# Half-array matmuls ordered in turn, a moved exponential and two plain products first, in a three-block kernel on one core

**Trace summary.** How to read it: one execution, slowest core, us unless ns; L and a number is a source line. 1 busy time by engine, 2 the same in 40 slices (tenths; PEclk the granted TensorE clock), 3 DMA queues, 4 the chain that set the end, 5 groups by cost and what they waited for, 6 DMA issues and landing times. The chain is left out here.

```text
span 3411.3 us, 39577 instructions
## 1 busy us (share of the span) xinstructions
PE 3180.0 (93%) x16462; PEld 1831.1 (54%) x16462; DVE 1504.4 (44%) x2407; ACT 708.9 (21%) x1111; POOL 0.2 (0%) x4
## 2 busy tenths in 40 slices
PE   7999999999998899998999988999999999999998
PEld 3476645444445433322323232887546886878875
DVE  2654146613757422212222222545435756475663
ACT  2210132413028100000000001011521332331413
POOL 0000000000000000000000000000000000000000
PEclk9999999999999999999999999999999999999999
DMA  7301035222022489999999999122112211121210
GB/s 267 124 2 51 25 114 189 87 85 94 16 74 77 169 356 427 428 428 427 428 427 428 428 427 376 60 107 79 50 50 74 75 50 67 57 74 50 74 50 25
DMA packets 120306, 588.36 MB, mean 172 GB/s; under 512 B 8896, under 2 KB 11072, under 8 KB 95424
## 3 DMA queue, kind: packets, MB, share of 16 engines
q1 hardware_dynamic: 120128, 585.83, 43.0%
HBM read 583.72 MB, written 2.10 MB: 172 GB/s over the span
## 5 line engine op out<-in xcount | busy, mean ns | idle before, releaser
L467 PE MATMUL ps<-hT,weight_ring 128*128 128x512 f32 x1216 | 536.0, 598 | 8.4 <-PEq L822 4.4
L467 PE MATMUL ps<-work,weight_ring 128*128 128x512 f32 (+1 forms) x944 | 409.4, 586 | 9.0 <-PEq L397 8.0
L467 PEld LDWEIGHTS ps<-hT,weight_ring 128*128 128x128 f32 x1216 | 230.1, 192 | 290.6 <-issue 288.5
L467 PEld LDWEIGHTS ps<-work,weight_ring 128*128 128x128 f32 x944 | 176.8, 192 | 201.4 <-issue 195.6
L328 DVE TENSOR_TENSOR work<-work,ps 128x512 f32<-128x512 f32 x196 | 134.7, 687 | 239.9 <-PE ps L454 235.2
L2412 PE MATMUL ps<-weight_ring,work 128*64 128x512 f32 x928 | 211.1, 598 | 27.2 <-DMA weight_ring<-in_w_up 18.5
L454 PE MATMUL ps<-weight_ring 128*128 128x256 f32 x896 | 202.8, 379 | 0.0
L2545 DVE SCALAR_TENSOR_TENSOR xT<-ps,mod,xT 128x512 f32<-128x512 f32 x128 | 96.1, 751 | 226.0 <-PE ps L2430 223.6
L454 PEld LDWEIGHTS ps<-weight_ring 128*128 128x128 f32 x896 | 169.9, 190 | 24.6 <-issue 1.9
L454 PE MATMUL ps<-hT,weight_ring 128*128 128x256 f32 x704 | 162.5, 387 | 8.1 <-PEq L397 4.2
L454 PE MATMUL ps<-weight_ring,spare_slot 128*128 128x256 f32 x704 | 161.4, 383 | 4.4 <-DVE weight_ring L294 4.4
(11 more groups left out here) (437 smaller groups left out, 4088.0 us busy)
## 6 DMA issues: line engine op xcount, KB each, us to landing
weight_ring<-in_w_up SPq DMA_DIRECT2D x31, 2048.0 KB, 38.2
weight_ring<-in_w_down SPq DMA_DIRECT2D x28, 2048.0 KB, 40.3
weight_ring<-in_w_gate SPq DMA_DIRECT2D x27, 2048.0 KB, 40.3
work<-in_w_down SPq DMA_DIRECT2D x26, 2048.0 KB, 40.3
work<-in_w_gate SPq DMA_DIRECT2D x21, 2048.0 KB, 40.3
weight_ring<-in_w_in_odd SPq DMA_DIRECT2D x20, 2048.0 KB, 7.8
weight_ring<-in_w_in SPq DMA_DIRECT2D x17, 2048.0 KB, 9.0
work<-in_w_up SPq DMA_DIRECT2D x17, 2048.0 KB, 36.8
```

Source lines behind the costliest of these rows:

```text
L467: ins = pe.matmul(bank[0:m, 0:f], w[:, k, where:where + m], src[:, k, 0:ntok], start=k == 0, stop=k == kt - 1)
```

**Starting point.**

| what | value |
| --- | --- |
| median of three runs | 3418.85 us (3414.22 to 3422.47) |
| the profiled execution's own time | 3413.04 us |
| its span | 3411.3 us |
| mean granted TensorE clock | 0.983 |
| TensorE busy | 3180.0 us, 93% |
| TensorE weight loads busy | 1831.1 us, 54% |
| VectorE busy | 1504.4 us, 44% |
| ScalarE busy | 708.9 us, 21% |
| one chain step beside output tiles (odd groups 2 to 4) | products 1.71 us, tile 3.70 us; a new step every 5.27 us |
| VectorE in such a step | one eviction and four state operations, 0.69 us each; in some steps a weight sum of 1.22 us |
| VectorE in some steps of the first odd group | besides these two more operations, 1.42 us |

**Reference program.**

```python
# block 1, RWKV time mix: decay and rate from two small products, then a recurrence over tokens
w = jnp.exp(-DECAY_SCALE * jax.nn.sigmoid((w0 + jnp.tanh(wd) @ w_up).astype(jnp.float32)))
a = jax.nn.sigmoid((a0 + ad @ a_up).astype(jnp.float32))
...
    sa = jnp.einsum('bhvk,bhk->bhv', state, nkk_t)
    state = (state * w_t[:, :, None, :]
             + sa[..., None] * b_t[:, :, None, :]
             + v_t[..., None] * k_t[:, :, None, :])
    y_t = jnp.einsum('bhvk,bhk->bhv', state, r_t)
```

**Change tried.** Half-array matmuls are reordered in four places so that consecutive calls use different halves (grams and outputs of the RWKV block, its decay and rate products, the chain of the odd layer); waits, banks and the order of the sigmoids follow. The even layer's first block does products 1 and 2 first. The odd layer's first exponentials stand one tile earlier, ahead of the next sigmoids.

```diff
+PLAIN_FIRST = (1, 2, 6, 7, 5, 3, 4)
-def seven_tiles(ch, tiles, b, natural, dst, before=None):
+def seven_tiles(ch, tiles, b, natural, dst, before=None, plain_first=False):
...
-        a(act.copy(d11, ps.rearrange("p (m t) -> p m t", m=2)), sig)
+        a(act.copy(d11, ps.rearrange("p (m t) -> p m t", m=2)), None if plain_first else sig)
+        if plain_first:
+            a(act.copy(d12, ps.rearrange("p (m t) -> p m t", m=2)), sig)
...
-    for p in PRODUCTS:
+    if plain_first:
+        evictions[2], evictions[6] = (None, add((d11, d11, ADD), after_copy=True)), (None, add((d12, d12, ADD)))
+    for p in PLAIN_FIRST if plain_first else PRODUCTS:
...
                             if n == normed_from and j == 0 and norm:
                                 norm.wait(pe, k)
+                            if n == normed_from + 1 and j == 0 and norm and kind[1] == 2:
+                                norm.wait(pe, 4 + k)
...
-    def decay_products(pe):
-        pe.wait_ge(aux.sem, aux.at(32))
-        pe.wait_ge(th_ready.sem, th_ready.at(1))
-        for j in range(4):
-            product(pe, ps[:, 4 + j, :], wup[0:64, j * P:(j + 1) * P], th[0:64, :])
-
-    def rate_products(pe):
-        for j in range(4):
-            pe.wait_ge(lora_out.sem, lora_out.at(j + 1))
-            product(pe, ps[:, 4 + j, :], wup[64:128, j * P:(j + 1) * P], lora[64:128, :])
+    def decay_and_rate_products(first):
+        def part(pe):
+            if first == 0:
+                pe.wait_ge(aux.sem, aux.at(32))
+                pe.wait_ge(th_ready.sem, th_ready.at(1))
+            for j in (first, first + 1):
+                bank = 4 + 2 * (j - first)
+                if first:
+                    pe.wait_ge(lora_out.sem, lora_out.at(2 * (j - first) + 2))
+                product(pe, ps[:, bank, :], wup[0:64, j * P:(j + 1) * P], th[0:64, :])
+                product(pe, ps[:, bank + 1, :], wup[64:128, j * P:(j + 1) * P], lora[64:128, :])
+        return part
...
     def pair_grams(j):
         def part(pe):
-            for e in range(2):
-                rows = slice(64 * e, 64 * e + 64)
-                for i, key in enumerate((bT, kdT)):
...
-                    for s in range(4):
-                        cols = slice(s * P, (s + 1) * P)
-                        ins = pe.matmul(ps[:, B0 + 2 * e + i, cols], key[rows, j, cols], rdT[rows, j, cols],
+            for i, key in enumerate((bT, kdT)):
+                if j >= 1:
+                    pe.wait_ge(masked.sem, masked.at(4 * j - 2 + 2 * i))
+                    pe.wait_ge(y_sum.sem, y_sum.at(j))
+                for s in range(4):
+                    cols = slice(s * P, (s + 1) * P)
+                    for e in range(2):
+                        rows = slice(64 * e, 64 * e + 64)
+                        ins = pe.matmul(ps[:, B0 + 2 * i + e, cols], key[rows, j, cols], rdT[rows, j, cols],
                                         start=True, stop=True)
...
-            for e in range(2):
-                rows, hc = slice(64 * e, 64 * e + 64), slice((2 * j + e) * HD, (2 * j + e + 1) * HD)
-                for s in range(4):
-                    cols = slice(s * P, (s + 1) * P)
-                    pe.matmul(ps[rows, bank, cols], u[:, s, hc], mb[2 * e][:, s, :], start=False, stop=False,
-                              skip_group_check=True)
-                    ins = pe.matmul(ps[rows, bank, cols], vN[:, s, hc], mb[2 * e + 1][:, s, :],
-                                    start=False, stop=e == 1 and s == 3, skip_group_check=True)
+            for s in range(4):
+                cols = slice(s * P, (s + 1) * P)
+                for i, rows_of in enumerate((u, vN)):
+                    for e in range(2):
+                        rows, hc = slice(64 * e, 64 * e + 64), slice((2 * j + e) * HD, (2 * j + e + 1) * HD)
+                        ins = pe.matmul(ps[rows, bank, cols], rows_of[:, s, hc], mb[2 * i + e][:, s, :],
+                                        start=False, stop=i == 1 and s == 3, skip_group_check=True)
...
-        seven_tiles(ch, tiles, b, natural, quarters(dst, natural))
+        seven_tiles(ch, tiles, b, natural, quarters(dst, natural), plain_first=b == 0)
...
     def products(i):
         def part(pe):
-            for d in range(2):
-                c = i if d == 0 else 7 - i
-                s, rows = c // 2, slice(64 * (c % 2), 64 * (c % 2) + 64)
-                if i == 0:
-                    pe.wait_ge(natural.sem, natural.at(8))
-                    pe.wait_ge(by_dve.sem, by_dve.at(18))
-                else:
-                    pe.wait_ge(stepped.sem, stepped.at(2 * i - 1 + d))
-                for h in range(4):
-                    cols = slice(h * P, (h + 1) * P)
+            if i == 0:
+                pe.wait_ge(natural.sem, natural.at(8))
+                pe.wait_ge(by_dve.sem, by_dve.at(18))
+            else:
+                pe.wait_ge(stepped.sem, stepped.at(2 * i))
+            for h in range(4):
+                cols = slice(h * P, (h + 1) * P)
+                for d, c in enumerate((i, 7 - i)):
+                    s, rows = c // 2, slice(64 * (c % 2), 64 * (c % 2) + 64)
                     ins = pe.matmul(ps[:, 3 + d, cols], ed[d][rows, s, cols], I[rows, s, cols], start=True, stop=True)
...
-    for where, part in ((tB, log(0)), (tB + 3, exponents(0)), (tI, log(1)), (tI + 2, to_natural(0)), (tI + 3, exponents(1)),
+    for where, part in ((tB, log(0)), (tB + 2, exponents(0)), (tI, log(1)), (tI + 2, to_natural(0)), (tI + 3, exponents(1)),
```

More of the change, by code:

```diff
@@ L985, in tanh, with sigmoids, part @@
         a(act.activation(th[0:64, :], lora[0:64, :], ACT.Tanh), th_ready)
[L987 to L990, removed]
+    def sigmoids(first):
+        def part(a, act):
+            for j in (first, first + 1):
+                for i, (out, bias) in enumerate(((before, "w0"), (key, "a0"))):
+                    a.after(products, 2 * j + i + 1)
+                    a(act.activation(out[:, j, :], ps[:, 4 + 2 * (j - first) + i, :], ACT.Sigmoid, bias=ch.v(bias, j)),
+                      lora_out)
+        return part
     def key_roots(a, act):
@@ L1006, in log_decays @@
         v(dve.memset(keep.rearrange("p (c t) -> p c t", t=64)[:, :, 0:1], 0.0))
-        v.after(lora_out, 4)
+        v.after(lora_out, 7)
         v(dve.tensor_scalar(before, before, -DECAY, None, MUL))
@@ L1046, in rwkv_prepare @@
     beside.add(k_at[0], None, tanh)
-    beside.add(k_at[1], decay_products, lambda a, act: sigmoids(a, act, 0, before, "w0"))
-    beside.add(k_at[2], rate_products, lambda a, act: sigmoids(a, act, 4, key, "a0"), log_decays)
+    beside.add(k_at[1], decay_and_rate_products(0), sigmoids(0))
+    beside.add(k_at[2], decay_and_rate_products(2), sigmoids(2), log_decays)
     beside.add(k_at[3], None, exponents, key_squares)
@@ L1322, in part @@
         def part(pe):
-            for e in range(2):
-                rows = slice(64 * e, 64 * e + 64)
-                for i, key in enumerate((bT, kdT)):
[L1326 to L1330, removed]
-                    for s in range(4):
-                        cols = slice(s * P, (s + 1) * P)
-                        ins = pe.matmul(ps[:, B0 + 2 * e + i, cols], key[rows, j, cols], rdT[rows, j, cols],
+            for i, key in enumerate((bT, kdT)):
[7 more added lines that the diff above has]
+                        ins = pe.matmul(ps[:, B0 + 2 * i + e, cols], key[rows, j, cols], rdT[rows, j, cols],
                                         start=True, stop=True)
-                    ins.then_inc(grams.sem, 1)
-                    grams.total += 1
+                        if s == 3:
+                            ins.then_inc(grams.sem, 1)
+                            grams.total += 1
         return part
@@ L2948, in part @@
         def part(pe):
-            for d in range(2):
-                c = i if d == 0 else 7 - i
-                s, rows = c // 2, slice(64 * (c % 2), 64 * (c % 2) + 64)
-                if i == 0:
-                    pe.wait_ge(natural.sem, natural.at(8))
-                    pe.wait_ge(by_dve.sem, by_dve.at(18))
-                else:
-                    pe.wait_ge(stepped.sem, stepped.at(2 * i - 1 + d))
-                for h in range(4):
-                    cols = slice(h * P, (h + 1) * P)
+            if i == 0:
[7 more added lines that the diff above has]
+                    s, rows = c // 2, slice(64 * (c % 2), 64 * (c % 2) + 64)
                     ins = pe.matmul(ps[:, 3 + d, cols], ed[d][rows, s, cols], I[rows, s, cols], start=True, stop=True)
-                ins.then_inc(kv.sem, 1)
-                kv.total += 1
+                    if h == 3:
+                        ins.then_inc(kv.sem, 1)
+                        kv.total += 1
         return part
```

**After the run.** Change in run time: -1.4%.

The kernel after takes 3365.11 us (median of four runs, 3361.61 to 3368.57) against 3417.57 us before in the same job (3414.22 to 3422.47): ratio 0.9855, 95% interval 0.9837 to 0.9872, that is 52 us less. The forecast was 3381 us with 3371 as the lower end; the kernel came out faster than that.

What follows compares the result with a forecast made beforehand. TensorE, busy 93% of the span, was taken as the bound. Chain 22 less 2 us, grams 6.5, outputs 5, decay and rate products 3.5, even layer 3: 38 us off 3418.85, so 3381 us, 8 in 10 between 3371 and 3398.

Steps and rivals of the forecast that it cites:

- the exponentials' new place saves ScalarE, which is off the path: 0: Odd layer: moving the first exponentials one tile earlier saves only ScalarE time, off the path, so 0 us.
- The chain's term, 20 us: Odd layer's chain: 448 x 49 ns, 22 us, less 2 us because VectorE nearly fills the first odd group's steps.
- the saving of 49 ns for each of the 448 instructions: Odd layer's chain: row halves overlap, 107 ns each falling to 58 ns, 22 us before a deduction.
- the 2 us allowed: First odd group's chain: 2 us taken off the 22 us because VectorE nearly fills the steps there.
- Grams and outputs of the RWKV block, forecast 11.5 us: RWKV block: grams 128 x 51 ns, 6.5 us; outputs from 13.3 to 8.2 us, 5 us.
- 58 and 64 taken: Alternating halves: 58 ns an instruction assumed for row halves, 64 ns for column halves.
- Decay and rate products, forecast 3.5 us: Decay and rate products: 2 x 3.70 us halved by alternating halves, put at 3.5 us.
- the even layer, 3 us "or a little more": Even layer's first block: a plain product needing no sum fills product 6's 2.97 us wait, saving 3 us or more.
- The way to a slower kernel: Row halves with 128-column weights don't overlap and the chain's merged wait shows: 3431 us; slower given chance 0.02.
- the chain's merged wait: Slower case, chain: waiting for both state updates shows one, 0.7 us, in each of 28 steps, 20 us lost.
- the five priced terms: Savings forecast: chain 20 us net, grams 6.5, outputs 5, decay and rate products 3.5, even layer 3; 38 in all.

Runs made afterwards that it cites:

- 15.0 by the run: The kernel after with only the odd layer's chain products undone, one direction after the other, each waiting for its own state: 3380.15 us, ratio 0.9906.

**Why the prediction was wrong.**

**The outcome.** The kernel became 52 us faster, 3417.6 to 3365.1 us, from three causes. The half-array orders are the largest: with all four undone and nothing else the kernel took 3395.0 us, 30 us more. The second is the place of the odd layer's first exponentials: with them alone put back it took 3381.8 us, 16.7 us more. The third, two plain products at the head of the even layer, is worth about 4 us by the trace (the run without them took 5.8 us more, within its interval of 8). The forecast was 38 us less, to 3381 us.

**The failed step: "the exponentials' new place saves ScalarE, which is off the path: 0".** The change puts the odd layer's first exponentials on ScalarE one tile earlier. ScalarE is indeed idle four fifths of the time, but who waits for it is VectorE, and VectorE evicts TensorE's banks. Before, VectorE waited 5.29 us for the second exponential with the eviction of a finished tile behind that wait in its program; with three banks TensorE then idled 2.40 us in each of the four groups, and in three of them its next product took 5.3 or 5.4 us instead of 3.62. After, in the second group, VectorE waits 0.65 us, and in no group does TensorE wait for an eviction of a product. Two runs pin the cause on VectorE's queue. With the exponentials late but VectorE's wait moved behind the eviction, TensorE's wait for evictions fell from 10.6 to 1.5 us; the kernel took 3373.9 us, as another wait arose, 7.5 us ahead of transposes. With VectorE's later work on the same keys moved out of that one's way too, the kernel took 3367.2 us, 2.1 above that of the full change, with the late exponentials and the table load in front of them still there. The row that would have told it, 10.6 us of waiting for VectorE's evictions at the projection products, was in TensorE's waits before the change. The prediction read only how busy each engine is in the stretches touched, and took TensorE to wait little where the change acts; it didn't ask which wait for ScalarE's result stands ahead of an eviction.

**The chain's term, 20 us, was too large: 12.5 us by the trace, 15.0 by the run.** The chain is the odd layer's seven steps of eight products for two directions, 448 instructions in the four groups. The mechanism held. Neighbours in different row halves do overlap with 128-column weights: the sixteen instructions of a step went from 1.71 to 1.16 us. By single starts in the trace, the two of a pair start 6 or 7 ns apart (in the grams mostly 36), and pairs 112 ns. The Trainium skill, page "TensorE: Matmul & The Clock Gate", section "Part 3: Packing small matmuls — row/col tiling", has concurrent matmuls in different row groups start about 4 ns apart; here it was somewhat more. What failed is the saving of 49 ns for each of the 448 instructions, from 107 to 58. The pace before, 107 ns, isn't that of sixteen serial instructions: the second direction already began 0.55 us after the first, before that was through. And a step of 1.09 us from its first instruction to the next tile's is eight pairs of 112 ns, 0.9 us, and 0.2 us more where half-array and full-array matmuls meet, which the order within a step doesn't touch. As much again, 0.2 us, falls on the tile beside it: its eight instructions take 3.63 us and not eight times 0.43. Where one full-array group follows another in the trace, no such loss shows. The Trainium skill, page "TensorEngine Tiling (Array Packing)", section "Key Properties", states that a change of tiling mode drains the engine; the trace fits that, with 0.4 us for going in and out, before and after the change. Of the chain's gain 0.55 us is left in each of the 21 steps of the three later groups. In the first group VectorE fills the steps, as the prediction said, but that took more than the 2 us allowed: of 3.8 us only 1.0 was kept, with TensorE now waiting 1.52 and 0.26 us for the states and 0.98 us for VectorE behind the chain.

**Grams and outputs of the RWKV block, forecast 11.5 us, measured 10.0.** Spacings came to 64 and 62 ns against 58 and 64 taken. In the trace one stretch at the half clock near 335 us, that before didn't have, hides about 1 us of it.

**Decay and rate products, forecast 3.5 us, measured 3.4; the even layer, 3 us "or a little more", measured 4.9 at its head and 3.7 at its end.** Both steps held. (The forecast's own working, half of 2 x 3.70, gives 3.7 and not 3.5.) Product 2 fills the wait of 2.97 us, and the product behind it takes 3.62 us instead of 5.38. Later in the layer the kernel after has a stretch at the half clock near 2270 us, that before didn't have, and gives 1.1 us back by the layer's end.

**The way to a slower kernel** needed row halves that don't overlap; they do. It also took the chain's merged wait, one for both states where there had been one for each, to show in all 28 steps; it shows in two, 1.8 us in all.

So the direction, the half-array mechanism and four of the five priced terms were right or near, one term was oversized by 5 to 8 us, and one place of the change, put at nothing, gave 17 us. The two errors go opposite ways: by the traces the priced terms gave 30 us and not 38, and that the total came as near as it did is partly luck.

**What to carry to other kernels.**

When a piece of work moves on an engine that is mostly idle, don't stop at that engine: look up who waits for its result, and what stands behind that wait in the waiter's own program. If these are evictions, and banks are few, the wait reaches TensorE: here 5.29 us of VectorE's waiting cost it 2.40 us and, in three of four groups, a product at the half clock. The list of TensorE's waits named the eviction before the change was made.

For matmuls on half of the array, put neighbours on different halves, and size the gain by single starts rather than by a group's mean spacing: blocks one after the other may already overlap where they meet, and going in and out of half-array matmuls (0.4 us a time here) costs the same afterwards.

**What the runs showed of the hardware.**

A short wait of TensorE can cost more than itself. Granted clock (PEclk, 1.00 is 2.4 GHz) around the 2.40 us wait of the kernel before, columns: stretch, span, busy us (count) of PE, PEld, DVE, ACT, POOL, clock, DMA share, GB/s:

```profile
2822.00:2825.00 3.00, 3.00 (x16) 2.64 (x15) 0.00 (x0) 2.95 (x3) 0.00 (x0) 1.00 0.09 10
...
2829.60:2832.00 2.40, 2.36 (x6) 1.92 (x7) 2.35 (x2) 0.63 (x1) 0.00 (x0) 0.50 0.53 194
```

The level fell to 1.2 GHz just as the engine went back to work, and the product took 1.7 us longer on top of the 2.40. It isn't certain to happen: the same wait of 2.40 us in the first group before the change was followed by a product at full pace, and so were two of those with the exponentials put back, of which the second row is one:

```profile
2657.21 3.72 PE L454 MATMUL ps<-spare_slot,weight_ring 128*128 128x256 f32 x16 [2.40 <-DVE work L328]
```

```profile
3003.22 3.72 PE L463 MATMUL ps<-spare_slot,weight_ring 128*128 128x256 f32 x16 [2.40 <-DVE work L333]
```

Three of four such waits before, and two of four there, had the slow product behind them. What decides it these runs don't show. Nor is the slow product all loss. The last row is the third group's; there, with the product at full pace, TensorE soon waited for VectorE again:

```profile
3030.44 1.97 PE L2954 MATMUL ps<-masks,work 128*128 128x128 f32 x16 [1.05 <-DVE work L3075]
```

Against the kernel after, that group lost 3.9 us in all, and the two with the slow product 4.4 each: VectorE was behind either way, and the lower clock cost 0.4 us net.

Column halves overlap as well as row halves: the outputs, with 64-column weights on all rows, went from 3.32 us for 32 instructions, 104 ns each, to 62 ns each, and by single starts in the trace the two weight loads of a pair also begin 6 or 7 ns apart. At 353.18 us, for one, a weight load of 137 ns starts 1 ns after a matmul of 273 ns. The Trainium skill, page "TensorE: Matmul & The Clock Gate", section "Part 3: Packing small matmuls — row/col tiling", lists a weight load as overlapping matmuls in flight only where the row group differs; here the rows are the same, and the measurement decides.
